# State-space stage in chunks of 2 steps in place of 4, on one Trainium2 core

## The chip, the core and the metric

The kernel runs on one core of a Trainium2 chip. The core has a matrix engine (TensorE, PE in the profile, with its weight loads as PEld), a vector engine (VectorE, DVE), an activation engine (ScalarE, ACT), GpSimd (POOL) and a queue for DMAs (SyncE, SP). Each engine runs its own instructions in order and waits on semaphores for the others. SBUF has 128 partitions; matmuls write to PSUM, which has eight banks of 512 float32 a partition. The metric is the device time of one execution in microseconds; smaller is better.

## The reference

A decoder trunk of 2 layers over 272 tokens (16 learned ones and 256 of the sequence), 2048 wide. A layer projects the stream to the inputs of three token mixers (a diagonal complex state space on 1024 channels, forgetting attention, and attention over keys that an indexer selects), norms and joins their outputs, projects them back, and has a gated MLP with a short convolution behind it. What matters here is the state-space mixer:

```python
ab_re, ab_im = mag * jnp.cos(li * dt), mag * jnp.sin(li * dt)
...
bu_re = jnp.einsum('gpc,btgc->btgp', bb_re, ug)
bu_im = jnp.einsum('gpc,btgc->btgp', bb_im, ug)
a_re = jnp.broadcast_to(ab_re, (1, n) + ab_re.shape)
a_im = jnp.broadcast_to(ab_im, (1, n) + ab_im.shape)
_, _, s_re, s_im = lax.associative_scan(_complex_affine_combine, (a_re, a_im, bu_re, bu_im), axis=1)
y = (jnp.einsum('gcp,btgp->btgc', c_re.astype(f32), s_re)
     - jnp.einsum('gcp,btgp->btgc', c_im.astype(f32), s_im))
y = y.reshape(bsz, n, SSM_WIDTH) + d_skip.astype(f32) * uf
```

There are 64 groups (`g`) of 16 channels (`c`), each with 64 complex states (`p`), so 4096 complex states, and a recurrence over all 272 tokens. `lax` evaluates it as a scan; any equal form will do.

## The kernel before

**Weights.** All large products run with their weights split into a high part (fp32r) and a low part. Weights come in blocks of 512 KB over SP into four slots `raw`; ACT casts the high part (`cast`, L901), DVE subtracts it for the low part (`low_part`, L1267), PE makes three products a tile from them. A slot is refilled when DVE has made its low part; ACT may cast into a slot's `w_hi` when PE has used the block four before. So each block costs PE 24 products of 272 columns, ACT one cast and DVE one subtraction.

**The stage of the change** is the input projection, 60 blocks, with the state-space mixer woven into it by hand. Its order is written out: 17 steps (`STEPS`), two for each of the eight groups m of 128 channels, and in each step up to four places at which a block or a piece of side work (turning the keys of the sparse attention, a key norm, the forget gate) stands. `blocks_at(step, pos)` says which block stands where; PE, ACT and DVE walk through the same steps.

**The mixer by chunks.** The 272 tokens are `NJ` chunks of `CH` steps (68 of 4). `read_tile` puts the channels' inputs into `proj` so that the j-th token of all chunks lies together. For each group m:

1. DVE, even step: `turns_of` (angles of all chunks, and `decay`, the factors of the scan), `input_terms` and `input_powers` (B times the powers of the eigenvalues, tile `abp`), `output_terms` and `output_powers` (C times the powers, tile `cap`). ACT makes the cosines and sines from the turns (`wave_table`).
2. PE, end of the even step: `decay_transposes`, 2 CH transposes of `abp` (L563), which ACT copies to `abt`.
3. PE, odd step, after one block: `chunk_sums` (L586), what each chunk adds to the states, for four sets of rows e, real and imaginary part c, and CH tokens s; 32 products of 32 rows.
4. DVE, odd step: `turn_sums` (L1558, L1559) multiplies the sums by the table, so that the recurrence becomes real; `scan_sums` (L1564 and the scan L1566) runs over the chunks; `turn_back` (L1572, L1573) and `make_states` (L1581) give the states at the chunks' ends. One `low_part` stands between each two of these.
5. PE, odd step, after a second block: `chunk_kernel` (L573), the kernel inside a chunk; it waits for `p_read`, that is for `turn_sums`, since it writes to a bank of the same PSUM. ACT copies it (L1000), DVE adds the skip (`kernel_skip`, L1547).
6. PE, next even step, after two blocks: `chunk_outputs`, products of the inputs with the kernel (L595) and of the states with `cap` (L600), after `skip_made` and `s_made`.

After the last group's outputs come the transposes of the values, the index scores and the gate, and then attention. In the last layer only the tokens from 14 on are wanted as queries, and GpSimd clears the first 14 columns of the query tiles in `proj`. The late queries' tiles (`DQ0`) are filled in the attention stage, long after the mixer; `late_rope` on PE then turns them.

Of the kernel before, what the change touches and what calls it, by code (L numbers as in the profile page):

```python
# [19 lines left out]
P = 128  # L20
D_MODEL, SEQ, N_META, DEPTH = 2048, 256, 16, 2
NT = SEQ + N_META
# [59 lines left out]
U0, CKV, FFIW, IQ0, FK0, FV0, FQ0, DQ0, IK, PADT = 0, 8, 9, 10, 18, 22, 26, 30, 34, 35  # L82


CH = 4
NJ = NT // CH
PW = CH + 1
TILES_IN = 2 * PHASES["in"][0]
# [79 lines left out]
CONST = {}  # L168
_at = 0
for _name, _cols in (("ident", P), ("ones", P), ("perm", P), ("rope_c", NT), ("rope_s", NT), ("time", NT),  # L170
                     ("causal", MASK_T), ("sel", 2 * HEADS), ("later", NT // 2)):
    CONST[_name] = (_at, _cols)
    _at += _cols
CONST_COLS = _at
# [14 lines left out]
def hybrid_trunk(nc, x, stream, consts, params, ssm_b, ssm_c, w_kv, out):  # L189
    with ExitStack() as ctx:  # L190
# [89 lines left out]
        terms, e = place("terms", [P, 2, 8, PW, GROUP], at=e)  # L280
        table, e = place("table", [P, 4, 4, NJ], at=e)
        turns, e = place("turns", [P, 2, 4, NJ], at=e)
        decay, e = place("decay", [P, 4, 2 * NJ], at=e)
        states, e = place("states", [P, 4, 2, NJ], at=e)
        rot, e = place("rot", [P, 3, 4, 2, NJ], at=e)
        fgate, e = place("fgate", [8, 2, NT], at=e)
# [119 lines left out]
        @block.gpsimd  # L406
        def _(pool):
            nc.gpsimd.memset(ones[:, :], 1.0).then_inc(ones_made, 1)
            for l in range(DEPTH):

                if l:
                    pool.wait_ge(mean_made, 2 * l + 1)
                else:
                    pool.wait_ge(par_loaded, 16)
                pool.dma_start(cst[:, :], consts).then_inc(mix_loaded, 16)
                pool.dma_start(wkv[:, :], w_kv[l]).then_inc(mix_loaded, 16)
                pool.dma_start(b_st[:, :, :, :, :], ssm_b[l]).then_inc(mix_loaded, 16)
                pool.dma_start(c_st[:, :, :, :, :], ssm_c[l]).then_inc(mix_loaded, 16)
                nc.gpsimd.memset(abp[:, :, :, :, :], 0.0).then_inc(zeroed, 1)
                nc.gpsimd.memset(cap[:, :, :, :, :, :], 0.0).then_inc(zeroed, 1)  # L420
                nc.gpsimd.memset(kexp[:, :, :, :], 0.0).then_inc(zeroed, 1)
                if l == DEPTH - 1:
                    nc.gpsimd.memset(proj[:, IQ0:IQ0 + 8, 0:LAST_T0[0]], 0.0).then_inc(zeroed, 1)
                    nc.gpsimd.memset(proj[:, FQ0:FQ0 + 8, 0:LAST_T0[0]], 0.0).then_inc(zeroed, 1)


        @block.tensor
        def _(pe):
# [138 lines left out]
            def chunk_kernel(l, m):  # L567

                pe.wait_ge(cap_made, l * UT + m + 1)
                pe.wait_ge(p_read, l * UT + m + 1)  # L570
                for c in range(2):
                    for e in range(4):
                        mm = pe.matmul(ps[32 * e:32 * e + 32, 6, 0:P], abp[:, CH - 1, c, e, :],  # L573
                                       cap[:, m % 2, c, e, 0:CH, :].rearrange("p k q -> p (k q)"), start=c == 0, stop=c == 1)
                mm.then_inc(k_mm, 1)

# [117 lines left out]
            def late_rope(l, r):  # L694

                pe.wait_ge(roped, l * ROPES + r)
                if r == 13:
                    pe.wait_ge(glu_sd, l + 1)
                pe.wait_ge(psum_free, first_group(l, "late") + (r - 13) // 2 + 1 + 2)
                pe.matmul(ps[:, rope_bank(r), 0:NT], const("perm"), rope_tile(r), start=True, stop=True).then_inc(rot_made, 1)  # L700

# [191 lines left out]
        def _(act):  # L893
# [62 lines left out]
            for l in range(DEPTH):  # L956
# [32 lines left out]
                def read_transposes(m):  # L989

                    act.wait_ge(abt_mm, l * UT + m + 1)
                    act.activation(abt[:, :, :, :].rearrange("p s c q -> p (s c q)").rearrange("p (b t) -> p b t", b=2), ps[:, 4:6, :],
                                   ACT.Copy).then_inc(abt_made, 1)

                def read_kernel(m):

                    act.wait_ge(k_mm, l * UT + m + 1)
                    for e in range(4):
                        rows = slice(32 * e, 32 * e + 32)
                        last = act.activation(kexp[rows, :, e, :], ps[rows, 6, 0:P].rearrange("p (k q) -> p k q", k=CH), ACT.Copy)  # L1000
                    last.then_inc(kexp_made, 1)

                def read_outputs(m):
# [1147 lines left out]
```

## Time and profile before

| | us |
|---|---|
| median of 3 runs | 2600.36 (2599.11 to 2600.39) |
| profiled execution, span of its instructions | 2599.2 |
| PE busy | 2520.1 (97%) |
| DVE busy | 1799.7 (69%) |
| ACT busy | 1268.2 (49%) |
| GpSimd busy | 12.2 (0%) |

For the profiled execution the profile gives the span from the first instruction to the last; the median of the timed runs is 1.2 us above it. The granted TensorE clock was 0.987 of full speed over the span.

The rows below come from these views. The page's sections give shares of the span by engine and the chain that ended last. The table by stretches has, after each stretch and its length, for PE, PEld, DVE, ACT and POOL the busy time and the number of instructions begun, then the granted clock (1.00 is 2.4 GHz, 0.50 is 1.2 GHz), the DMA share and GB/s. The groups by line have the line, engine, operation, tiles (out<-in), shapes and count, then busy us and mean ns of one, then the idle time just before them and what ended it. The timeline has start and length in us, engine, line and operation; equal neighbours are merged, so that a row's length ends with its last one, and an idle time stands in brackets. On PE the length contains the pipeline's latency, so what a row costs is read from its start to the start of the next row. A float32 product is there as two passes, a transpose as one. The table of waits has the sum in us, how often, and the longest.

### The profile page before, as it was taken

The page shows a single profiled execution, that of the slowest core. Times are in us where ns is not written, and L with a number is a line of the kernel's source. Part 1 is how long each engine was busy: PE and PEld are TensorE (multiplying, and loading weights), DVE is VectorE, ACT ScalarE, POOL GpSimd, SP SyncE. Part 2 cuts the span into 40 slices and gives each one's busy share as a digit, 9 for nine tenths or more (in the row PEclk, how much of TensorE's full clock was granted, in tenths as well). Part 3 has the DMA queues.
Part 4 walks back from the last instruction along what each step waited for, and adds up shares of the span by engine and source line. Part 5 has one row for each costly group of instructions (what it writes and reads, how often), then busy time and mean ns, then how long its engine had stood idle before and what let it go on. Part 6 is the DMA issues. An engine that isn't in the chain of part 4 may idle for free.

```text
span 2599.2 us, 54124 instructions
## 1 busy us (share of the span) xinstructions
PE 2520.1 (97%) x21046; PEld 2408.2 (93%) x21046; DVE 1799.7 (69%) x2875; ACT 1268.2 (49%) x2048; POOL 12.2 (0%) x21
## 2 busy tenths in 40 slices
PE   7999999899999999999989999998999999999997
PEld 7999789799999999999989997887999999998886
DVE  8898587776666666555478985877766666665555
ACT  6454466354444444433354544663655555543433
POOL 0000000000000000000000000000000000000000
PEclk9999999999999999999999999998999999999998
DMA  5433133355555555555544332333555556555553
GB/s 203 145 123 131 60 112 107 122 169 175 167 178 175 172 175 169 179 171 178 172 168 144 131 123 66 114 106 123 173 178 190 180 179 190 180 179 193 186 189 113
DMA packets 109873, 401.83 MB, mean 155 GB/s; under 512 B 12193, under 2 KB 12321, under 8 KB 109729
## 3 DMA queue, kind: packets, MB, share of 16 engines
q1 hardware_dynamic: 108576, 395.15, 46.5%
q0 software_dynamic: 1152, 4.63, 0.5%
q8 instruction: 106, 1.74, 0.3%
q14 instruction: 39, 0.31, 0.0%
HBM read 397.51 MB, written 2.23 MB: 154 GB/s over the span
## 4 chain that ended last, share of the span: by engine, by line
PE 88%; DVE 8%; ACT 2%; issue 2%; DMA 0%; ACTq 0%; DVEq 0%; SPq 0%
PE ps L471 19%; PE ps L472 18%; PE ps L473 18%; PE ps L487 6%; PE ps L625 4%; PE ps L627 3%; PE ps L626 3%; PE ps L489 3%; PE ps L780 3%; PE ps L586 1%; PE ps L767 1%; PE ps L748 1%; PE ps L715 1%; PE ps L595 1%; DVE h L1361 1%
## 5 line engine op out<-in xcount | busy, mean ns | idle before, releaser
L901 ACT ACTIVATE w_hi<-raw 128x1024 fp32r<-128x1024 f32 x728 | 768.0, 1058 | 784.7 <-PE ps L473 550.9
L1267 DVE TENSOR_TENSOR w_lo<-raw,w_hi 128x1024 fp32r<-128x1024 f32 x528 | 639.0, 1224 | 493.4 <-ACT w_hi L901 492.0
L473 PE MATMUL ps<-x_hi,w_hi 128*128 128x272 f32 (+1 forms) x2816 | 804.7, 286 | 0.0
L472 PE MATMUL ps<-x_lo,w_hi 128*128 128x272 f32 (+1 forms) x2816 | 802.9, 285 | 0.0
L471 PE MATMUL ps<-x_hi,w_lo 128*128 128x272 f32 (+1 forms) x2688 | 767.3, 285 | 0.3 <-DVE w_lo L1267 0.3
L472 PEld LDWEIGHTS ps<-x_lo,w_hi 128*128 128x128 f32 x2816 | 530.3, 188 | 0.0
L473 PEld LDWEIGHTS ps<-x_hi,w_hi 128*128 128x128 f32 x2816 | 530.0, 188 | 0.0
L471 PEld LDWEIGHTS ps<-x_hi,w_lo 128*128 128x128 f32 x2688 | 507.2, 189 | 0.8 <-DVE w_lo L1267 0.8
L487 PE MATMUL ps<-g_both,w_hi 128*128 128x512 f32 x704 | 246.7, 395 | 0.0
L627 PE MATMUL ps<-x_hi,w_hi 128*128 128x272 f32 (+1 forms) x832 | 238.9, 287 | 0.0
L626 PE MATMUL ps<-x_lo,w_hi 128*128 128x272 f32 (+1 forms) x832 | 238.7, 287 | 0.0
L471 PE MATMUL ps<-g_both,w_lo 128*128 128x272 f32 x704 | 203.6, 289 | 0.0
L473 PE MATMUL ps<-g_both,w_hi 128*128 128x272 f32 x704 | 203.5, 289 | 0.0
L472 PE MATMUL ps<-g_both,w_hi 128*128 128x272 f32 x704 | 203.0, 288 | 0.0
L489 PE MATMUL ps<-g_both,w_lo 128*128 128x256 f32 x704 | 197.2, 280 | 0.0
L471 PE MATMUL ps<-y_hi,gated_w 128*128 128x272 f32 (+1 forms) x512 | 154.4, 302 | 9.5 <-DVE h L1425 8.2
L1969 DVE SCALAR_TENSOR_TENSOR conv<-ps,cpar,conv 128x271 f32<-128x271 f32 (+1 forms) x352 | 159.5, 495 | 4.5 <-ACT conv L1203 1.4
L487 PEld LDWEIGHTS ps<-g_both,w_hi 128*128 128x128 f32 x704 | 132.1, 188 | 31.2
L626 PEld LDWEIGHTS ps<-x_lo,w_hi 128*128 128x128 f32 x832 | 157.3, 189 | 1.2
L627 PEld LDWEIGHTS ps<-x_hi,w_hi 128*128 128x128 f32 x832 | 156.7, 188 | 0.0
L473 PE MATMUL ps<-y_hi,w_hi 128*128 128x272 f32 (+1 forms) x512 | 148.0, 289 | 0.0
L471 PEld LDWEIGHTS ps<-g_both,w_lo 128*128 128x128 f32 x704 | 133.1, 189 | 0.0
(304 smaller groups left out, 4077.8 us busy)
## 6 DMA issues: line engine op xcount, KB each, us to landing
raw<-stream SPq DMA_DIRECT2D x744, 512.0 KB, 3.3
h<-x SPq DMA_DIRECT2D x4, 544.0 KB, 5.4
out<-h SPq DMA_DIRECT2D x4, 544.0 KB, 2.7
cst<-consts POOLq DMA_DIRECT2D x2, 724.0 KB, 5.1
wkv<-w_kv POOLq DMA_DIRECT2D x2, 512.0 KB, 5.8
b_st<-ssm_b POOLq DMA_DIRECT2D x2, 512.0 KB, 6.8
c_st<-ssm_c POOLq DMA_DIRECT2D x2, 512.0 KB, 8.4
par<-params SPq DMA_DIRECT2D x1, 466.0 KB, 10.9
```

The source lines that it names most:

```text
L471: pe.matmul(acc, lo_w[:, kk, cols], hi, start=k == 0, stop=False)
L472: pe.matmul(acc, w_hi[:, slot, kk, cols], lo, start=False, stop=False)
L473: mm = pe.matmul(acc, w_hi[:, slot, kk, cols], hi, start=False, stop=k == tiles - 1)
L487: pe.matmul(ps[:, bank + j, 0:2 * n].rearrange("p (h t) -> p h t", h=2), w_hi[:, slot, kk, cols], hi_lo, start=k == 0, stop=False)
L489: mm = pe.matmul(ps[:, bank + j, 0:n], lo_w[:, kk, cols], hi_lo[:, 0, :], start=False, stop=k == tiles - 1)
L625: pe.matmul(acc, lo_w[:, kk, :], x_hi[:, k, t0:NT], start=k == 0, stop=False)
L626: pe.matmul(acc, hi_w[:, kk, :], x_lo[:, k, t0:NT], start=False, stop=False)
L627: mm = pe.matmul(acc, hi_w[:, kk, :], x_hi[:, k, t0:NT], start=False, stop=k == DT - 1)
L780: mm = pe.matmul(ps[:, 2 * (g % 2) + j, 0:NT], raw[:, n % SLOTS, kk, j * P:j * P + P], proj[:, U0 + k, :], start=k == 0, stop=k == UT - 1)
L901: act.activation(w_hi[:, slot, :, :], raw[:, slot, :, :], ACT.Copy).then_inc(hi_made, 1)
L1267: dve.tensor_tensor(w_low(phase, slot), raw[:, slot, :, :], w_hi[:, slot, :, :].bitcast(F32), ALU.subtract).then_inc(in_lo_made if phase = ...
L1969: last = dve.scalar_tensor_tensor(out=cv[:, j, tap:NT], in0=ps[:, 2 * odd + j, 0:NT - tap], scalar=cpar[:, odd, 2 + 2 * tap + j:3 + 2 * ta ...
```

## The change

The chunk length `CH` becomes 2, and with it the number of chunks `NJ` becomes 136. The sizes that are written with `CH`, `NJ` and `PW` follow. The 16 products of the chunk sums have 136 columns in place of 32 with 68; there are 4 transposes in place of 8 and they fit one PSUM bank; the kernel inside a chunk has 2 parts of 32 columns, not 4; the outputs have 2 products with the kernel (272 and 136 columns) in place of 4, and 16 with the states (135 columns) in place of 32 (67). Turns, tables, decay, sums, scan and states are twice as long; the terms and powers of B have 2 steps in place of 4, those of C 3 in place of 5. The order in which blocks, side work and the mixer's parts stand on each engine is the same. Constants have 272 columns of `later` in place of 136. `decay` moves to the place of the late queries' tiles in `proj`, which are empty during the mixer; in the last layer GpSimd clears their first columns only after the last states are made, and the first late turn on PE waits for that.

```diff
--- before.py
+++ after.py
@@ -82,7 +82,7 @@
 U0, CKV, FFIW, IQ0, FK0, FV0, FQ0, DQ0, IK, PADT = 0, 8, 9, 10, 18, 22, 26, 30, 34, 35
 
 
-CH = 4
+CH = 2
 NJ = NT // CH
 PW = CH + 1
 TILES_IN = 2 * PHASES["in"][0]
@@ -168,7 +168,7 @@
 CONST = {}
 _at = 0
 for _name, _cols in (("ident", P), ("ones", P), ("perm", P), ("rope_c", NT), ("rope_s", NT), ("time", NT),
-                     ("causal", MASK_T), ("sel", 2 * HEADS), ("later", NT // 2)):
+                     ("causal", MASK_T), ("sel", 2 * HEADS), ("later", 2 * NJ)):
     CONST[_name] = (_at, _cols)
     _at += _cols
 CONST_COLS = _at
@@ -280,7 +280,7 @@
         terms, e = place("terms", [P, 2, 8, PW, GROUP], at=e)
         table, e = place("table", [P, 4, 4, NJ], at=e)
         turns, e = place("turns", [P, 2, 4, NJ], at=e)
-        decay, e = place("decay", [P, 4, 2 * NJ], at=e)
+        decay, _ = place("decay", [P, 4, 2 * NJ], at=high + 4 * NT * DQ0)
         states, e = place("states", [P, 4, 2, NJ], at=e)
         rot, e = place("rot", [P, 3, 4, 2, NJ], at=e)
         fgate, e = place("fgate", [8, 2, NT], at=e)
@@ -421,7 +421,10 @@
                 nc.gpsimd.memset(kexp[:, :, :, :], 0.0).then_inc(zeroed, 1)
                 if l == DEPTH - 1:
                     nc.gpsimd.memset(proj[:, IQ0:IQ0 + 8, 0:LAST_T0[0]], 0.0).then_inc(zeroed, 1)
-                    nc.gpsimd.memset(proj[:, FQ0:FQ0 + 8, 0:LAST_T0[0]], 0.0).then_inc(zeroed, 1)
+                    nc.gpsimd.memset(proj[:, FQ0:FQ0 + 4, 0:LAST_T0[0]], 0.0).then_inc(zeroed, 1)
+
+                    pool.wait_ge(s_made, UT * (l + 1))
+                    nc.gpsimd.memset(proj[:, DQ0:DQ0 + 4, 0:LAST_T0[0]], 0.0).then_inc(zeroed, 1)
 
 
         @block.tensor
@@ -570,7 +573,7 @@
                 pe.wait_ge(p_read, l * UT + m + 1)
                 for c in range(2):
                     for e in range(4):
-                        mm = pe.matmul(ps[32 * e:32 * e + 32, 6, 0:P], abp[:, CH - 1, c, e, :],
+                        mm = pe.matmul(ps[32 * e:32 * e + 32, 6, 0:32 * CH], abp[:, CH - 1, c, e, :],
                                        cap[:, m % 2, c, e, 0:CH, :].rearrange("p k q -> p (k q)"), start=c == 0, stop=c == 1)
                 mm.then_inc(k_mm, 1)
 
@@ -696,6 +699,8 @@
                 pe.wait_ge(roped, l * ROPES + r)
                 if r == 13:
                     pe.wait_ge(glu_sd, l + 1)
+                    if l == DEPTH - 1:
+                        pe.wait_ge(zeroed, 3 * (l + 1) + 3)
                 pe.wait_ge(psum_free, first_group(l, "late") + (r - 13) // 2 + 1 + 2)
                 pe.matmul(ps[:, rope_bank(r), 0:NT], const("perm"), rope_tile(r), start=True, stop=True).then_inc(rot_made, 1)
 
@@ -989,7 +994,7 @@
                 def read_transposes(m):
 
                     act.wait_ge(abt_mm, l * UT + m + 1)
-                    act.activation(abt[:, :, :, :].rearrange("p s c q -> p (s c q)").rearrange("p (b t) -> p b t", b=2), ps[:, 4:6, :],
+                    act.activation(abt[:, :, :, :].rearrange("p s c q -> p (s c q)"), ps[:, 4, 0:2 * CH * P],
                                    ACT.Copy).then_inc(abt_made, 1)
 
                 def read_kernel(m):
@@ -997,7 +1002,7 @@
                     act.wait_ge(k_mm, l * UT + m + 1)
                     for e in range(4):
                         rows = slice(32 * e, 32 * e + 32)
-                        last = act.activation(kexp[rows, :, e, :], ps[rows, 6, 0:P].rearrange("p (k q) -> p k q", k=CH), ACT.Copy)
+                        last = act.activation(kexp[rows, :, e, :], ps[rows, 6, 0:32 * CH].rearrange("p (k q) -> p k q", k=CH), ACT.Copy)
                     last.then_inc(kexp_made, 1)
 
                 def read_outputs(m):
```

## Rows read from the trace of the kernel before

**Rows 1.** The page: span, busy shares by engine, and the chain by engine.

```profile
span 2599.2 us, 54124 instructions
...
PE 2520.1 (97%) x21046; PEld 2408.2 (93%) x21046; DVE 1799.7 (69%) x2875; ACT 1268.2 (49%) x2048; POOL 12.2 (0%) x21
...
PE 88%; DVE 8%; ACT 2%; issue 2%; DMA 0%; ACTq 0%; DVEq 0%; SPq 0%
```

**Rows 2.** Table by stretches: groups 3 and 6, then seven of each layer.

```profile
148.10:179.36 31.26, 31.26 (x352) 30.13 (x353) 28.67 (x46) 17.02 (x27) 0.00 (x0) 1.00 0.30 102
...
237.02:266.77 29.75, 29.72 (x339) 28.16 (x338) 21.03 (x34) 12.82 (x23) 0.00 (x0) 1.00 0.31 107
65.99:266.77 200.78, 200.42 (x2327) 192.63 (x2327) 169.11 (x265) 96.00 (x166) 0.00 (x0) 1.00 0.38 127
1369.43:1568.52 199.09, 198.32 (x2339) 190.58 (x2340) 169.06 (x264) 95.88 (x166) 0.00 (x0) 1.00 0.39 128
```

**Rows 3.** Groups by line on DVE, shapes kept apart, whole span.

```profile
L1515 DVE TENSOR_TENSOR abp<-terms 64x512 f32<-64x512 f32 x32 | 21.9, 683 | 0.2
L1566 DVE TENSOR_TENSOR_SCAN rot<-decay,rot 128x544 f32<-128x544 f32 x16 | 20.7, 1292 | 0.5
...
L1558 DVE TENSOR_TENSOR rot<-ps,table 128x544 f32<-128x544 f32 x16 | 11.6, 722 | 28.5 <-PE ps L586 28.4
...
L1278 DVE TENSOR_TENSOR h<-h,first_pivot 128x1088 f32<-128x1088 f32 x4 | 4.9, 1286 | 0.0
...
L1714 DVE TENSOR_TENSOR_SCAN fgate<-ones_p,fgate 8x272 f32<-8x272 f32 x2 | 1.4, 712 | 0.1
```

**Rows 4.** Timeline of PE: outputs of group 3, transposes, sums, kernel of group 4.

```profile
161.85 1.37 PE L595 MATMUL ps<-proj,kexp 128*128 128x272 f32 x8
163.14 1.15 PE L600 MATMUL ps<-states,cap 128*32 128x67 f32 x64
164.22 0.40 PE L625 MATMUL ps<-x_hi,in_lo_b 128*128 128x272 f32 x1
...
170.85 1.03 PE L563 MATMUL ps<-cst,abp 128*128 128x128 f32 x8
171.72 0.62 PE L651 MATMUL ps<-proj,cst 128*128 128x272 f32 x2
...
175.29 2.02 PE L586 MATMUL ps<-proj,abt 32*128 32x68 f32 x64
177.24 0.40 PE L625 MATMUL ps<-x_hi,in_lo_b 128*128 128x272 f32 x1
...
180.85 0.64 PE L573 MATMUL ps<-cap,abp 128*32 128x128 f32 x16 [0.32 <-DVE rot L1559]
```

**Rows 5.** Timeline of DVE: group 4, start of its sums' turning, and its skip.

```profile
179.36 0.72 DVE L1558 TENSOR_TENSOR rot<-ps,table 128x544 f32<-128x544 f32 x1
...
187.91 0.35 DVE L1547 SCALAR_TENSOR_TENSOR kexp<-cst,par,kexp 128x128 f32<-128x128 f32 x1
```

**Rows 6.** Timeline of DVE and PE: group 7, end of the stage in layer 0.

```profile
266.77 0.72 DVE L1558 TENSOR_TENSOR rot<-ps,table 128x544 f32<-128x544 f32 x1 [3.65 <-PE ps L586]
...
272.36 0.34 DVE L1547 SCALAR_TENSOR_TENSOR kexp<-cst,par,kexp 128x128 f32<-128x128 f32 x1
...
272.76 1.47 PE L595 MATMUL ps<-proj,kexp 128*128 128x272 f32 x8 [0.30 <-DVE kexp L1547]
```

**Rows 7.** Table by stretches: a pause of PE, what follows, a shorter pause.

```profile
462.50:466.40 3.90, 0.00 (x0) 0.00 (x0) 3.90 (x13) 1.30 (x2) 0.00 (x0) 0.80 0.00 0
466.40:471.60 5.20, 5.15 (x22) 5.15 (x23) 4.10 (x4) 0.00 (x0) 0.00 (x0) 0.50 0.56 202
1836.80:1838.30 1.50, 0.03 (x2) 0.01 (x1) 1.41 (x3) 1.09 (x3) 0.00 (x0) 1.00 0.54 164
```

**Rows 8.** Waits from 62 to 275 us: DVE for the casts of ACT.

```profile
DVE in_lo_a L1267 <- ACT w_hi L901: 8.6, 6, 2.4
...
DVE in_lo_b L1267 <- ACT w_hi L901: 3.2, 3, 1.8
```

## Prediction

> **What bounds the kernel now.** I read the page's shares first, then the stretch that the change touches, engine by engine. Over the span TensorE (PE) is busy 97% and carries 88% of the chain that ended last, VectorE (DVE) is busy 69% [rows 1]. Taken alone this says: shorten PE's work and the time falls. But the change lies in two stretches of some 200 us, one a layer, and there the shares differ. I cut them at the start of `turn_sums` (L1558) of each group of 128 channels. Seven periods last 200.78 us in layer 0 and 199.09 us in layer 1; PE is idle for under 1 us in each sum, and DVE is busy 169.11 and 169.06 us, that is 84% [rows 2]. The period of group 3, which also holds the key norm and the forget gate, has DVE busy 28.67 of 31.26 us, that of group 6 only 21.03 of 29.75 [rows 2]. So DVE has 200.78 - 169.11 = 31.7 us of air in layer 0 and 30.0 in layer 1, about 4.4 us a period. Most of it stands before L1558, where DVE waits for PE's chunk sums, 28.4 us over both layers [rows 3]. PE bounds these stretches, but narrowly: the reader should see two engines of nearly equal load.
>
> **What it gives PE.** From start to next start on PE [rows 4]: the eight transposes take 171.72 - 170.85 = 0.87 us; four take 0.44, so 0.43 less. The chunk sums (64 passes) take 177.24 - 175.29 = 1.95 us, 31 ns a pass of 68 columns; afterwards there are 32 passes of 136. If each pass costs by its columns nothing is saved, if by its number 0.97; the outputs' passes of nearly the same width, 67 columns, take 1.08 us for 64, 17 ns each, so weight loading must be a good part of the 31 ns, and I take 0.55. The chunk kernel's 0.64 us falls to half its columns: 0.28 less. The kernel products stream 272 + 204 + 136 + 68 = 680 columns in 163.14 - 161.85 = 1.29 us; 272 + 136 = 408 remain, 0.52 less. The products with the states keep their columns (32 x 67 against 16 x 135): 0. Sum 1.78 us a group, between 1.23 and 2.20. If PE stayed the bound, that would be 14 x 1.78 = 25 us over the fourteen periods.
>
> **What it costs DVE.** A `tensor_tensor` takes 722 ns for 544 elements and 1286 ns for 1088, so 1.04 ns an element; the abp rows (64 partitions, 512 elements, 683 ns) cost the same an element. The scan takes 712 ns for 272 and 1292 for 544, 2.13 ns an element [rows 3]. With 136 chunks in place of 68, a group has 544 elements more in seven operations (decay, two of `turn_sums`, the add, two of `turn_back`, the states) and 272 more in two (turns): 4352 x 1.04 = 4.53 us. The scan grows by 544 x 2.13 = 1.16 us, the rounding of the turns by 0 to 0.28 (I take 0.14). Terms and powers shrink: 256 + 2 x 128 + 2 x 256 for the input side, 256 + 2 x 128 + 2 x 256 for the output side and 64 for the skip are 2112 elements, 2.20 us. **Net 3.63 us more a group**, twice what PE gains. This passes the 4.4 - 0.3 us of usable air only just, but PE becomes shorter too, and so the question is which of the two is longer afterwards: DVE (169.11 + 7 x 3.63 + 7 x 0.3 for the small gaps between dependent operations) = 196.6 us, PE 200.4 - 12.5 = 187.9 us. DVE is the bound by 1.2 us a period.
>
> A rule speaks against the change: the Trainium skill ("TensorEngine Tiling (Array Packing)", section PSUM Bottleneck) says that speeding up TensorE does not speed up the reading of its sums, which may then bound. Here the rows go further than the rule, since the sums to be read double; by the rule without the rows (reading unchanged) PE would stay the bound.
>
> The ring through both engines has to be looked at, too. From `turn_sums` to the skip DVE now needs 188.26 - 179.36 = 8.9 us without a wait [rows 5], and of the net the terms that lie in between are 6 x 0.57 + 1.16 - 0.07 = 4.5: 13.4 us. From the outputs of a group to the end of the next sums PE takes 177.24 - 161.85 = 15.4 [rows 4], less 1.5 for the products, transposes and sums: 13.9. Ring 27.3 us. DVE's average afterwards is 28.1, so the ring decides only in group 6, where DVE needs 21.03 + 3.93 = 25.0: 2.3 us are added there.
>
> **The sum, against the span of 2599.2 us.** Periods: layer 0 196.6 + 2.3 - 200.8 = -1.9; layer 1, by the same steps, 169.06 + 25.4 + 2.1 + 2.3 - 199.1 = -0.2. Before the first `turn_sums` of a layer DVE adds 1.27 (turns, decay) and saves 2.13 (terms, powers), and PE has shorter transposes and sums: -0.9 a layer, -1.8. **The tail**: after group 7's sums DVE has nothing but the chain to the skip, 266.77 to 272.70, and PE starts the outputs 0.06 us later [rows 6]; PE's cover for it, one weight block and the value transposes, is used up already. The whole +4.5 us is exposed, the products give 0.5 back: +4.0 a layer, +8.0. **The clock**: that leaves PE without work for some 4.8 us. After a pause of 3.9 us the granted clock stood at 0.50, the 1.2 GHz level, for the next 5.2 us; around one of 1.5 us it stayed at 1.00 [rows 7]. Work done at half clock for 5.2 us loses up to 2.6; what follows the stage is PE's outputs, transposes and index scores, not all by columns, so I take 2.0 a layer (0 to 2.9): +4.0. In group 3's period ScalarE's (ACT) five table operations, twice as long, stand before the casts that DVE waits for, and PE pauses for about 4 us: 0 to 3 over both layers, I take 1. Total -2.1 - 1.8 + 8.0 + 4.0 + 1.0 = **+9.1**, span 2608.3. The median of the timed runs stands 1.2 above the span: **2609 us**.
>
> The Trainium skill ("TensorE: Matmul & The Clock Gate", section Terms) prices a throttled stretch at its length times the missing share; by it the term would be 2 x 2.6 in place of 4.0 and the time 2610.
>
> The memset and the waits in layer 1 cost nothing: GpSimd has nothing queued behind, and the `zeroed` that the late turns wait for comes a whole index stage earlier; ahead of them on PE stand late products, which would be exposed if it came late. Shorter ACT copies (transposes, kernel) and smaller memsets cost nothing either, ACT being idle half the stretch [rows 2].
>
> **Rivals.** *PE stays the bound* (faster): if DVE's net were under 2.4 us a group, or its waits overlapped better, the periods would give 25 us, the lead-in 1.8, less the tail's 8: about 2581. For it, 97% and 88% [rows 1]; against it, operation lengths that hardly scatter. 8%. *The clock does not fall, or falls where nothing waits* (no change): 2600.4 + 9.1 - 5 = about 2604.5. The tail's pause is between the 1.5 and 3.9 us pauses' outcomes only if DVE is quicker than I think. 25%. *DVE keeps its waits for casts* (slower still): in layer 0 it waited 8.6 + 3.2 us for w_hi [rows 8]. I let them vanish, since DVE comes later to each; if ACT is later as well they remain, some 12 us a layer: up to 2633, half of it 2621. 12%. *The change does not halve the sums' time* because their columns stay the same: by the rows it alters PE alone, no term of the sum.
>
> **How the numbers follow.** Forecast (2605.6 to 2616) 55%; no change at 2604.5 25%; beyond 2616 12%; faster 8%. The unknown costs (clock 0 to 5.8, group 3 0 to 3, small gaps 0.2 to 0.5 us a period) reach from 2603 to 2616. Without the faster rival and half of the slowest one the range is 2598 to 2619. A measurement can tell 0.2% (5.2 us) from no change: faster 8%, within 25%, slower 67%.
>
> **What would show it.** In the after profile: `turn_sums` at 1.29 us and the scan near 2.45; no wait of DVE for the chunk sums in most periods; PE waiting for DVE before the chunk kernel and outputs; a PE pause of about 5 us before group 7's outputs with half clock behind it. Wrong would be a PE without waits in the stretches (then the time falls), or DVE with many waits for w_hi (then it rises further).

## The result, and the profile after

Eight runs of each kernel: 2607.24 us (2605.81 to 2608.15) with chunks of 2, 2599.98 us (2598.85 to 2601.15) with chunks of 4. The ratio is 1.0028, 95% interval 1.0019 to 1.0037: slower by 7.3 us, 1.8 us under the forecast of 2609 and inside the range. The profiled execution has a span of 2605.0 us, 5.8 more than before. In every run of either kernel whose span is listed the time stands 1.7 to 1.9 us above it, so the 1.5 us between 5.8 and 7.3 are scatter of executions (those of the kernel before go from 2598.85 to 2601.15 us).

The page of the changed kernel has, as [rows 1], the span, the busy shares, and the chain that ended last by engine:

```profile
span 2605.0 us, 51822 instructions
...
PE 2496.9 (96%) x19894; PEld 2379.1 (91%) x19894; DVE 1853.1 (71%) x2875; ACT 1270.9 (49%) x2048; POOL 9.3 (0%) x22
...
PE 74%; DVE 20%; issue 3%; ACT 2%; DMA 0%; DVEq 0%; ACTq 0%; SPq 0%
```

PE has 1152 instructions fewer and is busy 23 us less, DVE is busy 53 us more, and the chain shows what that did: PE's share falls from 88% to 74%, DVE's rises from 8% to 20%. On DVE, the groups by line (busy us, mean ns of one, then the idle time before them) confirm the durations that the working took from elements, 1284 ns for an operation on 1088 and 2425 for the scan:

```profile
L1571 DVE TENSOR_TENSOR_SCAN rot<-decay,rot 128x1088 f32<-128x1088 f32 x16 | 38.8, 2425 | 0.6
...
L1563 DVE TENSOR_TENSOR rot<-ps,table 128x1088 f32<-128x1088 f32 x16 | 20.5, 1284 | 4.4 <-PE ps L589 4.4
```

`turn_sums` (L1563, before L1558) now waits 4.4 us for PE's sums in all; before it was 28.4 [rows 3]. The table by stretches, as [rows 2] (length; busy us and instructions of PE, PEld, DVE, ACT, POOL; clock), has seven periods of each layer and the periods of groups 1, 3 and 6:

```profile
64.52:264.83 200.31, 189.72 (x1830) 179.30 (x1829) 193.32 (x265) 97.14 (x166) 0.00 (x0) 0.99 0.39 128
1368.89:1568.64 199.75, 189.31 (x1835) 179.01 (x1834) 193.32 (x266) 97.08 (x166) 0.00 (x0) 0.98 0.40 129
91.09:118.05 26.96, 25.98 (x262) 24.82 (x261) 26.70 (x36) 13.50 (x24) 0.00 (x0) 1.00 0.42 135
145.34:180.11 34.77, 32.11 (x288) 30.20 (x287) 32.02 (x46) 17.18 (x27) 0.00 (x0) 0.95 0.33 107
237.42:264.83 27.41, 26.50 (x257) 24.77 (x257) 24.60 (x34) 13.06 (x23) 0.00 (x0) 1.00 0.35 116
```

In group 1's period DVE is idle for 26.96 - 26.70 = 0.26 us and PE for 0.98: the bound has changed sides there, as forecast. DVE's work grew by (193.32 - 169.11) / 7 = 3.46 us a period. Yet the stretches are only 0.5 us shorter in layer 0 and 0.7 longer in layer 1. PE's side can be read off the timeline, group 3's outputs, then transposes, sums and kernel of group 4, as [rows 4]:

```profile
158.78 0.96 PE L598 MATMUL ps<-proj,kexp 128*128 128x272 f32 x4
159.67 1.13 PE L603 MATMUL ps<-states,cap 128*32 128x135 f32 x32
160.73 0.39 PE L628 MATMUL ps<-x_hi,in_lo_b 128*128 128x272 f32 x1
...
171.42 0.60 PE L566 MATMUL ps<-cst,abp 128*128 128x128 f32 x4
171.85 0.62 PE L654 MATMUL ps<-proj,cst 128*128 128x272 f32 x2
...
175.79 1.21 PE L589 MATMUL ps<-proj,abt 32*128 32x136 f32 x32 [0.32 <-ACT abt L997]
176.93 0.39 PE L628 MATMUL ps<-x_hi,in_lo_b 128*128 128x272 f32 x1
...
182.74 0.43 PE L576 MATMUL ps<-cap,abp 128*32 128x64 f32 x16 [2.54 <-DVE rot L1564]
183.10 0.39 PE L628 MATMUL ps<-x_hi,in_lo_b 128*128 128x272 f32 x1
```

From start to next start the kernel products take 0.89 us (before 1.29), those with the states 1.06 (1.08), the transposes 0.43 (0.87), the sums 1.14 (1.95), the chunk kernel 0.36 (0.58, from 180.85 to 181.43): 1.89 us less together. A pass of the sums with 136 columns takes 36 ns, one with 68 took 31: for them the number of passes counts far more than their columns. And at L576 PE waits 2.54 us for `turn_sums`, where it waited 0.32 before.

The end of the stage in layer 0, DVE and then PE, as [rows 6]:

```profile
264.83 1.29 DVE L1563 TENSOR_TENSOR rot<-ps,table 128x1088 f32<-128x1088 f32 x1 [2.48 <-PE ps L589]
...
274.94 0.34 DVE L1552 SCALAR_TENSOR_TENSOR kexp<-cst,par,kexp 128x128 f32<-128x128 f32 x1
...
275.34 1.73 PE L598 MATMUL ps<-proj,kexp 128*128 128x272 f32 x4 [5.04 <-DVE kexp L1552]
277.00 2.03 PE L603 MATMUL ps<-states,cap 128*32 128x135 f32 x32
278.96 0.42 PE L836 MATMUL ps<-cst,proj 24*96 24x24 f32 x3
```

From the start of `turn_sums` to the end of the skip DVE needs 10.45 us, 4.5 more than before, and nothing on PE covers it: 5.04 us without work (5.17 in layer 1). The clock answers with its lower level, as [rows 7]; the table has the pause and what follows it in layer 0, and layer 1 reads the same (0.84, then 0.50):

```profile
270.30:275.30 5.00, 0.00 (x0) 0.00 (x0) 4.86 (x6) 1.49 (x3) 0.00 (x0) 0.82 0.00 0
275.30:280.30 5.00, 4.96 (x44) 3.81 (x45) 1.48 (x6) 0.84 (x2) 0.00 (x0) 0.50 0.01 3
```

Cutting both profiled executions at the same instructions gives the account. The cuts are the first and the last `turn_sums` of a layer, the first product of the gate behind the index scores' start (L785 after, L780 before) and the first and last `gate` on ACT in the MLP; what the working had for each piece stands beside it.

| piece | forecast, us | measured, us |
|---|---|---|
| up to the first `turn_sums`, layer 0 | -0.9 | -1.5 |
| seven periods, layer 0 (group 3's tables among them) | -1.9 + 0.5 | -0.5 |
| tail and clock, layer 0 | +4.0 + 2.0 | +6.2 |
| index and attention, layer 0 | 0 | -1.0 |
| MLP, layer 0 | 0 | -2.2 |
| rest, and up to the first `turn_sums` of layer 1 | -0.9 | -1.6 |
| seven periods, layer 1 | -0.2 + 0.5 | +0.7 |
| tail and clock, layer 1 | +4.0 + 2.0 | +6.2 |
| index and attention, layer 1 | 0 | -2.0 |
| MLP and the rest | 0 | +1.9 - 0.4 |
| sum | +9.1 | +5.8 |

### The profile page after: what moved, and what is told of

It is laid out like the page before. It is cut to its first block, busy times and chain, and to the rows that moved or that the text cites. A ratio compares the mean times of both kernels' runs of the same rounds, so it can differ in the third digit from the quotient of the medians.

```text
span 2605.0 us, 51822 instructions
## 1 busy us (share of the span) xinstructions
PE 2496.9 (96%) x19894; PEld 2379.1 (91%) x19894; DVE 1853.1 (71%) x2875; ACT 1270.9 (49%) x2048; POOL 9.3 (0%) x22
## 3 DMA queue, kind: packets, MB, share of 16 engines
q0 software_dynamic: 1152, 4.77, 0.5%
## 4 chain that ended last, share of the span: by engine, by line
PE 74%; DVE 20%; issue 3%; ACT 2%; DMA 0%; DVEq 0%; ACTq 0%; SPq 0%
PE ps L474 19%; PE ps L475 18%; PE ps L476 18%; PE ps L490 6%; PE ps L492 3%; PE ps L785 2%; DVE in_lo_a L1272 2%; DVE rot L1571 1%; DVE in_lo_b L1272 1%; PE ps L772 1%; DVE h L1366 1%; DVE h L1360 1%; DVE rot L1563 1%; PE ps L753 1%; DVE rot L1564 1%
## 5 line engine op out<-in xcount | busy, mean ns | idle before, releaser
L490 PEld LDWEIGHTS ps<-g_both,w_hi 128*128 128x128 f32 x704 | 132.3, 188 | 30.8
L475 PEld LDWEIGHTS ps<-g_both,w_hi 128*128 128x128 f32 x704 | 132.4, 188 | 0.0
```

Source lines behind the costliest of these rows:

```text
L475: pe.matmul(acc, w_hi[:, slot, kk, cols], lo, start=False, stop=False)
L490: pe.matmul(ps[:, bank + j, 0:2 * n].rearrange("p (h t) -> p h t", h=2), w_hi[:, slot, kk, cols], hi_lo, start=k == 0, stop=False)
```

## The experiments

The ratios stand against runs of the kernel before on the same chip, whose medians lie between 2599.82 and 2600.30 us; differences from the changed kernel are taken from its median, 2607.24. Line numbers in the profiles are each kernel's own.

### Is PE's work or DVE's the bound? Less work on DVE, and more

The changed kernel with less DVE work: of the complex turning before and after the scan, one of the two multiplications and the add ahead of the scan and both multiplications behind it are left out, so that the states are not those of the recurrence; four operations on 1088 elements less a group.

```diff
-                dve.tensor_tensor(t1, sums, tripled(table[:, 0, :, :], 2, 2), ALU.mult)
-                dve.tensor_tensor(t2[:, :, ::-1, :], sums, ...).then_inc(p_read, 1)
+                dve.tensor_tensor(t1, sums, tripled(table[:, 0, :, :], 2, 2), ALU.mult).then_inc(p_read, 1)
...
-                mark(dve.tensor_tensor(t1, t1, t2, ALU.add))
-                after()
                 mark(dve.tensor_tensor_scan(...))
...
-                dve.tensor_tensor(t1, z, tripled(table[:, 0, :, :], 2, 2), ALU.mult)
-                mark(dve.tensor_tensor(t2[:, :, ::-1, :], z, ...))
...
-                dve.tensor_tensor(states[:, :, :, :], t1, t2, ALU.add).then_inc(s_made, 1)
+                dve.tensor_tensor(states[:, :, :, :], t1, z, ALU.add).then_inc(s_made, 1)
```

> The changed kernel without the second half of the complex turns: one multiplication of the sums, no add before the scan, no turning back (four DVE operations of 1088 elements left out a group; the states are not the recurrence's). DVE then has some 4.8 us less a group, 1.2 us less than in the kernel before. Theory (PE gained 1.8 to 2.2 us a group, which DVE hides): PE is the bound again, the fourteen periods give 25 to 31 us and the tail is as long as before, 2568 to 2577. Rival (PE's passes cost by their columns, and PE gained 1.2 us or less a group): 2582 to 2585. Rival (the blocks' casts or the ring bound, not DVE): 2595 and more.

Measured: 2570.59 us, ratio 0.989 (0.9875 to 0.9906). Seven periods of layer 0 and group 1's in its table by stretches:

```profile
64.62:254.01 189.39, 186.23 (x1830) 177.50 (x1829) 160.18 (x237) 97.70 (x166) 0.00 (x0) 1.00 0.41 136
89.12:114.44 25.32, 25.32 (x257) 24.38 (x258) 21.99 (x31) 13.43 (x24) 0.00 (x0) 1.00 0.44 142
```

With DVE at 160 us the stretch falls to 189.39, PE is busy in all of group 1's 25.32 us, and that is what PE needs when nothing keeps it: the same period lasted 27.46 us before, 2.14 more. Over groups 0, 1, 2, 5 and 6, where PE has no pause above 0.03 us in either kernel, the change takes 2.0 us a group from PE. The gain is there, and in the changed kernel DVE hides it in most periods.

The other way round, the kernel before with chunks of 4 and more DVE work: five operations more a group, which repeat others into tiles that are written again afterwards.

```diff
                 dve.tensor_tensor(t1, sums, tripled(table[:, 0, :, :], 2, 2), ALU.mult)
+                mark(dve.tensor_tensor(z, sums, tripled(table[:, 0, :, :], 2, 2), ALU.mult))
+                after()
+                mark(dve.tensor_tensor(z, sums, tripled(table[:, 0, :, :], 2, 2), ALU.mult))
...
+                mark(dve.tensor_tensor_scan(...))
+                after()
                 mark(dve.tensor_tensor_scan(...))
...
+                mark(dve.tensor_tensor(t1, z, tripled(table[:, 0, :, :], 2, 2), ALU.mult))
+                mark(dve.tensor_tensor(t2, z, tripled(table[:, 0, :, :], 2, 2), ALU.mult))
+                after()
```

> The kernel before (chunks of 4), each group with five repeated DVE operations between the sums and the states that change no result: 3.8 to 4.2 us more DVE work a group, on the same chain as in the change, and nothing of what PE gains. Theory: the tail grows by 3.8 to 4.2 us a layer and the clock falls behind it (1.7), DVE then needs about as long as PE in the periods, 0 to 5 us a layer: 2612 to 2622. Rival (the air of DVE hides all of it but the tail): 2611. Rival (the waits of DVE stay, so that the work adds up): 16 x 4 = 64 us, 2660.

Measured: 2624.02 us, ratio 1.0098 (1.0082 to 1.0113).

```profile
66.65:273.71 207.06, 201.49 (x2327) 192.61 (x2327) 196.22 (x301) 96.09 (x166) 0.00 (x0) 1.00 0.38 124
150.89:184.87 33.98, 32.18 (x355) 30.41 (x356) 32.47 (x51) 16.89 (x27) 0.00 (x0) 1.00 0.32 102
213.92:243.90 29.98, 29.98 (x341) 28.77 (x342) 29.11 (x47) 13.89 (x26) 0.00 (x0) 1.00 0.37 124
```

DVE's load of 196 us with PE's old work makes 207.06 us, 6.3 more than before, and 205.16 in layer 1, 6.1 more. Here DVE is idle for 9 to 11 us a layer, because the bound differs from period to period. The second and third rows are groups 3 and 5. In group 5, and likewise in 1, 2 and 6, PE still works without a pause above 0.03 us and the period is at most 0.3 us longer than before; groups 0, 3 and 4, in which DVE has more to do than PE, carry 6.0 of the 6.3 us (1.9, 2.7 and 1.4). So the stretch is longer than the total of either engine. The time is 2 us above the upper end expected, and far from what a load hidden everywhere but in the tail (2611) or a full addition (2660) would give. With the run above it brackets the change: load on DVE without PE's relief costs 24 us, PE's relief with less on DVE than before brings 29, relief and load together cost 7.

### The clock behind the tail

In the changed kernel PE gets 18 products that nobody reads, into a bank that is free there, while it waits for group 7's states.

```diff
                             transpose_values(l, 0)
+                            pe.wait_ge(in_read, l * TILES_IN + TILES_IN - 1)
+                            for i in range(18):
+                                pe.matmul(ps[:, 0, 0:P], ones[:, :], ones[:, :], start=True, stop=True)
```

> The changed kernel with 18 unread products of 128 columns (some 3.9 us of work at full clock) on PE between the value transposes and the last group's outputs, where PE pauses for 5.0 us in layer 0 and 5.2 us in layer 1. Theory (the pause lowers the granted clock to 1.2 GHz for the outputs and what follows): the clock stays at 1.00 there, the outputs take 1.9 us and not 3.7, the way on to the gate loses 0.5 less; 2 x (1.1 + 0.5 + 0.6) = 3 to 4.5 us off the changed kernel, 2603 to 2604. Rival (the stage's end is set by DVE and ACT alone, the slow clock is covered): no change, 2607.

Measured: 2603.96 us, ratio 1.0016 (1.0007 to 1.0025), 3.3 us less than without (3.7 by the spans, 2605.0 and 2601.3). The same place on PE in its timeline, and the clock in its table by stretches:

```profile
269.87 4.18 PE L821 MATMUL ps<-ones_p 128*128 128x128 f32 x36
275.07 0.96 PE L598 MATMUL ps<-proj,kexp 128*128 128x272 f32 x4 [1.03 <-DVE kexp L1555]
...
277.02 0.31 PE L839 MATMUL ps<-cst,proj 24*96 24x24 f32 x3
...
275.30:280.30 5.00, 4.51 (x59) 3.54 (x59) 3.47 (x11) 1.50 (x5) 0.00 (x0) 1.00 0.00 0
```

The outputs still wait for the skip, but the clock stays at 1.00 and they take 277.02 - 275.07 = 1.95 us, against 278.96 - 275.34 = 3.62 in the changed kernel. From the chunk kernel (L576) to the first product of the gate (L785) it is 14.51 us there and 12.30 here, in layer 1 14.63 and 12.42: the clock costs 2.2 us a layer at this place. By the Trainium skill's measure ("TensorE: Matmul & The Clock Gate", section Terms: throttled time times the missing share) 5.0 us at 0.50 would be 2.5, an estimate; the rows give 2.2. Of the 4.4 us over both layers 3.7 arrive in the span: index and attention of layer 0 took 267.6 us in this execution and 266.3 in the changed kernel's (on how far this piece varies, see below).

### ACT's tables in group 3, and the order on ACT

In the changed kernel the tables' five operations go behind the next place's block on ACT.

```diff
-                        if i == 1 and step % 2 == 0 and m < UT:
+                        if i == 2 and step % 2 == 0 and m < UT:
                             wave_table(m)
```

> The changed kernel with ACT's table operations of a group moved behind one more place of the even step (after the outputs' copy and the cast at the third place, not before them). In group 3's period of the changed kernel DVE waits 2.4 us a layer for a cast that stands on ACT behind the longer tables. Theory (that wait lengthens the DVE-bound stage): 4 to 5 us less, 2602 to 2603.5. Rival (the wait only moves to another cast or to the sums): within 1.5 us of 2607.

Measured: 2602.35 us, ratio 1.0009 (1.0000 to 1.0018), 4.9 us under the changed kernel. What it removes is a wait of DVE in group 3's period. Here is that place in the kernel before, then in the changed one, followed by ACT's rows there:

```profile
173.04 1.23 DVE L1267 TENSOR_TENSOR in_lo_b<-raw,w_hi 128x1024 fp32r<-128x1024 f32 x1 [0.38 <-ACT w_hi L901]
...
174.34 1.23 DVE L1272 TENSOR_TENSOR in_lo_b<-raw,w_hi 128x1024 fp32r<-128x1024 f32 x1 [2.38 <-ACT w_hi L906]
...
168.52 0.65 ACT L987 ACTIVATE turns<-turns 128x544 f32<-128x544 f32 x1
169.19 1.28 ACT L988 ACT_TABLE_LOAD   x1
...
173.24 2.02 ACT L906 ACTIVATE w_hi<-raw 128x1024 fp32r<-128x1024 f32 x2
```

ACT makes the tables from 168.52 us on, with a load of its function tables in between (1.28 us), and the casts for which DVE waits come only at 173.24. At the same place DVE waited 0.38 us before: it now arrives 0.54 us sooner after the block ahead, since C's terms are shorter, and the cast 1.46 us later, which makes the 2.38. With the tables moved, group 3's period is 32.32 us in place of 34.77, and DVE is busy for 31.95 of them:

```profile
145.84:178.16 32.32, 29.72 (x269) 27.93 (x269) 31.95 (x46) 17.18 (x27) 0.00 (x0) 0.95 0.33 115
```

The stretch loses 2.4 us in each layer by this alone.

### The scan's factors off DVE

`decay` is the one operation of 1088 elements that DVE need not make. In a first form ACT makes it, ahead of the last sine, where ACT seemed free.

```diff
-                dve.tensor_tensor(decay[:, :, :], mag[...].to_broadcast(...), spread(const("later"), 4), ALU.mult)
...
+                    for e in range(4):
+                        act.activation(decay[:, e, :], const("later"), ACT.Copy, scale=mag[:, 4 * m + e, CH:PW])
                     act.wait_ge(abs_made, n + 1)
                     act.activation(table[:, 0...
```

> The changed kernel with the scan's factors made on ACT (four scalings of 272 elements at the end of the tables) and not on DVE: DVE has 1.2 us less a group, ACT 1.3 us more. Theory (DVE bounds the periods of the stage): periods shorten by 1.2 us where DVE has no air, down to PE's own 26.5 to 27.2; over fourteen periods 5 to 12 us less, 2596 to 2602, unless ACT, later by 1.3 us with its casts, takes it back in group 3's period, where DVE already waits 2.4 us for a cast. Rival (PE or the ring through PE still sets the periods): within 2 us of 2607.

Measured: 2614.56 us, ratio 1.0058 (1.0044 to 1.0071): 7.3 us slower than the changed kernel, though DVE's seven periods fell to 186.20 us. Neither expectation has such a time, though the first names ACT's later casts as what could take the gain back. ACT's timeline in group 2's even step, and the waits (sum, times, longest) of the stretch, tell why:

```profile
113.19 1.75 ACT L995 ACTIVATE decay<-cst,mag 128x272 f32<-128x272 f32 x4
...
115.95 2.00 ACT L906 ACTIVATE w_hi<-raw 128x1024 fp32r<-128x1024 f32 x2
117.85 0.58 ACT L1002 ACTIVATE abt<-ps 128x512 f32<-128x512 f32 x1
...
DVE in_lo_b L1277 <- ACT w_hi L906: 7.3, 4, 4.0
...
PE ps L589 <- ACT abt L1002: 4.6, 2, 2.7
DVE in_lo_a L1277 <- ACT w_hi L906: 4.5, 4, 1.5
```

The four operations take 1.65 us, and behind them in ACT's queue stand the next two casts, and behind those the copy of the transposes, `abt`. DVE waits 11.8 us for casts where it waited 2.4, and PE 4.6 us for `abt` where it waited 1.3. ACT is busy about half of the stretch, but its order has no room at this place.

In a second form the same four operations stand right behind the copy of the transposes, with a semaphore that DVE awaits ahead of the scan.

```diff
                             read_transposes(m)
+                            scan_factors(m)
...
+                    if n:
+                        act.wait_ge(s_made, n)
+                    for e in range(4):
+                        last = act.activation(decay[:, e, :], const("later"), ACT.Copy, scale=mag[:, 4 * m + e, CH:PW])
+                    last.then_inc(decay_made, 1)
...
                 dve.wait_ge(p_read, l * UT + m + 1)
+                dve.wait_ge(decay_made, l * UT + m + 1)
```

> The changed kernel with the scan's factors made on ACT as in the run that got slower, but after the copy of the transposes, where ACT waits for PE's next block, and not ahead of the casts. DVE has 1.2 us less a group, and no cast and no copy is later. Theory (the periods are bound by DVE; in the slower run ACT's place made a ring through the copy of the transposes the bound): about 1 us less in ten to twelve of fourteen periods, 2594 to 2599. Rival (a ring through ACT or PE bounds the periods as closely as DVE does): 2604 to 2608.

Measured: 2600.19 us, ratio 1.0000 (0.9991 to 1.0009), 7.1 us under the changed kernel and 1.2 above the upper end expected. Group 1's period:

```profile
90.05:116.34 26.29, 25.55 (x257) 24.39 (x258) 25.70 (x35) 14.94 (x28) 0.00 (x0) 1.00 0.40 139
```

DVE's work falls from 26.70 to 25.70 us, the period from 26.96 to 26.29: so not the whole of the gain arrives, since PE now stands 0.74 us before its outputs, for the skip, and DVE 0.30 us for its sums. That is the ring through both engines, forecast at 27.3 us and here 26.3: from `turn_sums` to the skip 13.4, as forecast, from the outputs to the end of the sums 12.8 where 13.9 stood. It decides in groups 0 and 1 as soon as DVE's sum lies below it. In groups 5 and 6 PE's own work does, 28.52 of 28.52 and 27.08 of 27.43 us.

### All three, and two parts by themselves

The clock's filling, the later tables and the later factors together:

> The changed kernel with all three: the scan's factors on ACT after the transposes' copy, the tables one place later, and 18 unread products in the pause of PE before the last outputs. Theory (three separate costs: DVE's length, ACT's tables ahead of casts, the slow clock): 3.3 + 4.5 + 8 to 11 us off 2607, 2588 to 2592, faster than the kernel before. Rival (they cover each other): 2597 to 2601.

Measured: 2591.13 us, ratio 0.9969 (0.9956 to 0.9981), faster than both kernels, by 9.2 us against the one before (2600.30 on the same chip) and 16.1 against the changed one; the three alone give 3.3 + 4.9 + 7.1 = 15.3. What the same three would do with chunks of 4 was not tried. Its seven periods:

```profile
63.85:259.19 195.34, 188.98 (x1828) 178.83 (x1827) 186.00 (x258) 108.39 (x195) 0.00 (x0) 0.99 0.39 131
1359.69:1553.78 194.09, 186.33 (x1835) 176.11 (x1836) 186.01 (x257) 109.12 (x197) 0.00 (x0) 1.00 0.38 131
```

They are 5.4 and 5.0 us shorter than with chunks of 4 [rows 2], with the two engines nearly in balance, PE busy 188.98 and DVE 186.00 us in layer 0.

The kernel before with only `decay` in its new place, and with it the memset after the last states and PE's wait for it:

```diff
-        decay, e = place("decay", [P, 4, 2 * NJ], at=e)
+        decay, _ = place("decay", [P, 4, 2 * NJ], at=high + 4 * NT * DQ0)
...
+                    pool.wait_ge(s_made, UT * (l + 1))
+                    nc.gpsimd.memset(proj[:, DQ0:DQ0 + 4, 0:LAST_T0[0]], 0.0).then_inc(zeroed, 1)
```

> The kernel before (chunks of 4) with the change's other part alone: the factors in the late queries' tiles, the memset after the last states, and PE's wait for it. Theory: costs nothing, 2598.5 to 2601.5. Rival (the memset's wait or the place costs): above 2602.5.

Measured: 2600.63 us, ratio 1.0000 (0.9991 to 1.0009). The place, the memset and the wait cost nothing that the interval of 2.3 us to either side could show.

The account above left the MLP to be explained, in which the change alters no instruction. `PW` also sets the width of a table of powers among the constant parameters, 3 columns in place of 5, and all that lies behind it on the chip moves by 8 bytes a partition. The last kernel is the changed one with that table at its old width, its two further columns unread.

```diff
-("powers", PW)
+("powers", 5)
...
-    put("powers", np.tile(np.arange(PW), (P, 1)))
+    put("powers", np.tile(np.arange(5), (P, 1)))
```

> The changed kernel with the parameter table as wide as before (the powers keep 5 columns, of which 3 are read), so that all tiles of the MLP stand at their old SBUF addresses. In every kernel with chunks of 2 the 44 gates of layer 0's MLP took 512.7 us from first to last and those of layer 1 491.4, in every kernel with chunks of 4 514.9 and 489.5, though the code there is the same. Theory (the addresses do it, the table being 8 bytes narrower): 514.9 and 489.5 again, time 2607 to 2609. Rival (the shorter instruction stream ahead of the MLP does it): 512.7 and 491.4, time as the changed kernel's 2607.

Measured: 2609.59 us, ratio 1.0036 (1.0022 to 1.0050). The source view of the gate's line on ACT gives the first and the last of 44 starts in a layer; layers 0 and 1 of the changed kernel, and then of this one:

```profile
L1212 ACT ACTIVATE gate<-conv x44: 431/432/433, 548.7 to 1061.4; 128x272 f32<-128x272 f32 x44
...
L1212 ACT ACTIVATE gate<-conv x44: 430/432/433, 1849.3 to 2340.7; 128x272 f32<-128x272 f32 x44
```

```profile
L1212 ACT ACTIVATE gate<-conv x44: 431/432/433, 548.3 to 1063.1; 128x272 f32<-128x272 f32 x44
...
L1212 ACT ACTIVATE gate<-conv x44: 430/431/433, 1851.4 to 2340.9; 128x272 f32<-128x272 f32 x44
```

From first to last that is 512.7 and 491.4 us, and with the padded table 514.8 and 489.5. The kernel before has 514.9 and 489.5 in the same view, and so (within 0.1) have the two other kernels with the table of 5 columns; the seven with 3 columns all have 512.6 or 512.7 and 491.3 to 491.7. So the table's width does it, by the place of the tiles behind it as far as the edit goes. Over both layers of the change it comes to -0.3 us and decides nothing here. By which mechanism the place changes the time was not tried. The time of this run is 0.6 us above the range expected and 2.4 above the changed kernel's; its executions go from 2606.99 to 2610.54 us, the profiled one (2607.27) is among the shortest, and the intervals of the two ratios overlap, so whether the wider table costs time elsewhere is open.

## Why the prediction was right

**The bound.** The step from "PE 97% busy" to "DVE will bound the periods" holds. DVE's net was forecast at 3.63 us a group and measured 3.46; PE's gain at 1.78 and measured 1.9 by the rows and 2.0 by no_turns, above the forecast because the sums' passes cost by their number (0.81 us saved, 0.55 assumed). That error had little effect on the time, since DVE hides the gain in most periods. One reading was wrong without a consequence: the 28.4 us before L1558 are not most of DVE's air over both layers, which is 31.7 + 30.0 = 61.7. The PSUM rule of the Trainium skill that the prediction weighed ("TensorEngine Tiling (Array Packing)", section PSUM Bottleneck) speaks of copying sums out of PSUM, which does not get faster with TensorE. The trace agrees so far: PE's sums became shorter, and the two operations that read them went from 0.72 to 1.28 us each. But these are 2.6 of the 26.7 us that DVE works in group 1's period, so they are only a part of what bounds afterwards.

**The periods** came out at -0.5 and +0.7 where -1.4 and +0.3 stood. Two terms in them were mis-sized, and in opposite directions. Group 3's tables on ACT were taken at 1 us of a possible 0 to 3 over both layers; tables_later removes 4.9, outside that range. What was overlooked is that DVE comes to these casts sooner, with C's shorter terms, while ACT, with its tables longer, comes to them later: both add to the wait. On the other side DVE's periods without that wait were shorter than forecast: the growth of 3.46 in place of 3.63 gives 1.2 us a layer, and the gaps between dependent operations 0.26 us a period in place of 0.3 on top of the busy time.

**The ring** was forecast at 27.3 us, to decide only in group 6, with +2.3 us there. Group 6's period lasted 27.41 us with DVE busy in 24.60, the size forecast, but the ring did not close there. Its rows in the changed kernel, PE then DVE, and the same period in no_turns:

```profile
240.04 0.43 PE L576 MATMUL ps<-cap,abp 128*32 128x64 f32 x16 [0.89 <-DVE rot L1564]
251.19 0.85 PE L598 MATMUL ps<-proj,kexp 128*128 128x272 f32 x4
...
250.46 0.34 DVE L1552 SCALAR_TENSOR_TENSOR kexp<-cst,par,kexp 128x128 f32<-128x128 f32 x1
...
227.01:254.01 27.00, 26.97 (x262) 25.29 (x261) 19.80 (x30) 13.17 (x23) 0.00 (x0) 1.00 0.37 118
```

PE waits once, 0.89 us for `turn_sums` ahead of the chunk kernel; its outputs begin 0.39 us after the skip is made, with PE busy until then, and its own work alone takes 27.00 us. So it is PE that bounds this period. By the prediction's own terms PE needed 29.72 - 1.78 = 27.94 us there, more than the ring's 27.3, and the prediction did not weigh that. The number came out because the two lie so close, which is luck. The ring itself was 1.0 us shorter than forecast (26.3, decay_late) and decided no period that these runs show in the changed kernel.

**The tail** is the term that carries the result, and it held as written: chain +4.5 us, pause 5.0 to 5.2 us where some 4.8 stood. **The clock** was put at 2.0 a layer (0 to 2.9); at its place it is 2.2, and in the time of a run 3.3 over both layers by fill, against the 4.0. The rows give at most 2.6 a layer, so the upper end of 2.9 has no row. The rival in which the clock does not fall falls with the rows at 0.50, although fill, which takes the clock's part away, measures 2603.96 where this rival had 2604.5: without that part the change is slower by 0.16% (0.07 to 0.25), less than the 0.2% that the prediction called measurable.

**The rival with waits for casts** lost in the changed kernel (2.4 us of such waits in layer 0, all in group 3), but decay_act shows how near it was: 1.65 us of further work ahead of the casts brought it about. The memset and the wait in layer 1 cost nothing (place_only), as the prediction said.

**What the sum did not have.** The pieces outside the stage were put at nothing and moved by -1.0, -2.2, -2.0 and +1.9 us. The MLP's two follow the table's width (pad_powers). In index and attention the pauses are the same, but the lower clock behind them starts and ends elsewhere: before, the pause of 3.97 us ahead of L471's products was followed by 5.2 us at 0.50 [rows 7]; after, the same pause ends at 470.55 us, and the table by stretches has

```profile
470.60:471.40 0.80, 0.80 (x6) 0.80 (x7) 0.80 (x1) 0.00 (x0) 0.00 (x0) 1.00 0.50 82
471.40:474.80 3.40, 3.40 (x18) 3.40 (x17) 3.20 (x4) 0.00 (x0) 0.00 (x0) 0.52 0.84 278
```

so 0.8 us more at full clock and only 3.4 us near half. Summed over index and attention, what was lost at the lower level while PE worked, (1 - clock) times busy time in steps of 1.5 us, falls from 7.1 to 6.0 us in layer 0 and from 7.3 to 5.7 in layer 1, about what they became shorter by. The other kernels bear this out: in the eleven profiled executions, with the same code in this piece, layer 0's lasts 264.3 to 267.6 us and loses 4.2 to 7.8 at the lower level, and the one less the other stays within 259.8 to 260.7. It does not go by the chunk length: with chunks of 4, place_only has 267.2 us and dve_load 266.1. That the clock differs with when the pauses fall is a reading of the rows and was not tried. That the forecast came out only 1.8 us too high (3.3 by the spans) is thus partly luck: group 3's tables cost 3.9 more than stood in the sum, and pieces that did not stand in it at all gave 3.7 back (-1.0, -2.2, -2.0, +1.9 and -0.4).

## What to carry to other kernels

An engine with 97% of the span need not remain the bound of the stretch that a change touches: compare both engines' busy time period by period, and charge each shortening of the one with what it adds to the other. Then look at where the loop ends: a chain that is hidden in every round stands bare after the last one, and its pause also costs the clock behind it, which a few unread products took back here for 3.3 us. Work that is moved to a half-idle engine has to be put behind what others wait for in that engine's queue; the same four operations cost 7 us at one place of it and gained 7 at another.

## What the runs showed of the hardware that was not expected

- Two columns (8 bytes a partition) less in a table of constants changed the length of an MLP without any change of its instructions: 514.8 to 512.7 us in layer 0, 489.5 to 491.4 in layer 1; all eleven kernels lie within 0.3 us of one value or the other, by the width of their table.
- Passes with 32 rows cost 31 ns with 68 columns and 36 ns with 136; passes with 128 rows and 32 columns of weights cost 17 ns with 67 columns and 33 with 135. So halving the number of passes at equal columns saved 0.81 us a group in the sums and nothing in the outputs.
- After the same pause of 3.97 us the clock was at its lower level for 5.2 us in one kernel and for 3.4 us, 0.8 us later, in the other. Over eleven kernels the same index and attention code of layer 0 took 264.3 to 267.6 us, longer by what was lost at the lower clock.
- With DVE and PE at 196 and 201 us of work in a stretch, the stretch took 207: near balance the bound differs from period to period, and the stretch is longer than the total of either engine.
